# Layer norms: running sums of all feature groups on VectorE, one product with ones on TensorE

## The chip, the cores and the metric

The kernel runs on one core of one Trainium2 chip. The metric is the device time of one execution in microseconds (us), lower is better. A measurement of this kernel tells about 0.2% (5.5 us) from no change.

## What is computed

Two layers of a streaming encoder. A prompt of 512 tokens and a sample of 32 tokens run side by side as 544 columns; features (1024 of them) lie on the partitions in 8 groups of 128. Each layer is four blocks, each closed by a layer norm over the features of a token:

```python
def layer_norm(x, g, b):
    xf = x.astype(jnp.float32)
    mu = jnp.mean(xf, -1, keepdims=True)
    var = jnp.mean(jnp.square(xf - mu), -1, keepdims=True)
    return ((xf - mu) * lax.rsqrt(var + EPS) * g + b).astype(x.dtype)

def trunk_layer(x, ...):
    x = layer_norm(ALPHA * x + 0.5 * swiglu(x, lw['w_ffn1_in'], lw['w_ffn1_out']), g[0], b[0])
    mix, ... = token_mixing(x, ...)
    x = layer_norm(ALPHA * x + mix, g[1], b[1])
    x = layer_norm(ALPHA * x + memory_attend(x, mem_k, mem_v, lw['mem_w_q'], lw['mem_w_o']), g[2], b[2])
    x = layer_norm(ALPHA * x + 0.5 * swiglu(x, lw['w_ffn2_in'], lw['w_ffn2_out']), g[3], b[3])
```

So there are eight norms, four in each layer. The other outputs (caches, states, memory keys and values) are copies of intermediates.

## The kernel before

**Numbers.** Products are made of high and low parts. A value x is split into XH (rounded to the fp32r format) and XL = x - XH, a weight likewise into WH and WL; a product is XH*WH + XL*WH + XH*WL, three passes over 272 columns. A product of plain fp32 operands (those with `ONES`, a part of the constants tile CST) is one instruction that the profile records as two.

**Weights.** SyncE streams 450 chunks of 128x1024 through five slots. ScalarE makes WH of each (`convert`, called in order by `hi_to`), GpSimd or, inside the feed-forward blocks, VectorE makes WL (line 477 is GpSimd's). TensorE returns a slot with `w_used`.

**Output projections.** The last matrix of a block has 8 output groups m, each of two halves h of 272 tokens. Groups 0 to 5 are computed whole. `residual` (L1754) adds a group to the residual stream Y, adds Y to the running sum YS and, after ScalarE has squared it, SQ to QS. YS and QS are the tiles LNT 0 and 1, MEAN and RSTD are LNT 2 and 3, SQ are LNT 4 and 5.

**Groups 6 and 7** are the end of the block (`proj_end`, L737). TensorE computes half 0 of group 6, half 0 of group 7, then the half 1 of both (`second_half`, L635), so that the norm of half 0 runs beside the products of half 1. For the sum over the features of a token, TensorE multiplies by a matrix of ones, which also spreads the result over all partitions: `norm_sums` (L612) does so for YS and QS as they stand after group 5, split into high and low parts (`SUMS_`), and `norm_last` (L621) adds Y and SQ of groups 6 and 7 for one half, four fp32 products. The parts come from ScalarE (`sums_hi`, L1375) and VectorE (L1808 to L1812).

**VectorE in `layer_norm`** (L1764) then runs `residual_last(0)`, `head(0)` (mean and variance out of PSUM) and a hand-written order of 16 steps g, one for each half and group: `mul` (times RSTD), `sub` (minus MEAN) of the step two further on, `lo` (makes XL of the step before and raises `x_ready`). `residual_last(1)` stands at g = 2, `head(1)` at g = 6, ahead of `lo(0,6)`. ScalarE applies gain and bias (two activations for each step, one makes XH), and has `square_last(1)` behind its third step and a weight conversion behind its fourth.

**TensorE meanwhile** goes into the next block's `quad` (L530): four output groups at once, feature group c by feature group c as `x_ready` allows; for half 0 three outputs at first, the fourth from c = 4 on. `norm_last(l, i, 1)` is called between c = 3 and c = 4. Then half 1 follows, four outputs for each c. A quad follows seven of the eight norms.

Semaphores that the change touches: `st_kr`, `st_ck`, `st_pool` count the stores of three small outputs out of tiles that are written again later; VectorE waits for them at L2161, L2250 and L2289, ScalarE at L1495.

Of the kernel before, what the change touches and what calls it, by code (L numbers as in the profile page):

```python
# [20 lines left out]
F32 = mybir.dt.float32  # L21
# [132 lines left out]
def build(nc, io):  # L154
    with ExitStack() as ctx:
# [37 lines left out]
        SUMS_ = nc.alloc_sbuf_tensor_at("SUMS", [128, 4 * T], F32R, offset=LN0)  # L193
        ONESR = place("ONESR", 128, F32R)
# [120 lines left out]
        def ch(c, h):  # L315
# [9 lines left out]
                 "group_end h_ready ff_sum ff_hi ff_lo ff_mm ff_part ff_copy y_upd y_sq q_add sums_ok sums_hi stats_ready half_mm y_last sq_last st_s st_q st_rd var rstd ln_d y_fin "  # L325
# [6 lines left out]
                 "st_pool st_ck st_kr st_gla st_mem st_y waited").split()  # L332
# [149 lines left out]
        def _(pe):  # L482
# [129 lines left out]
            def norm_sums(n):  # L612

                pe.wait_ge(S["stats_ready"], n + 1)
                for i in (0, 1):
                    for h in (0, 1):
                        out = PS[:, 4 + 2 * i + h, 0:TH]
                        mm(out, ONESR[:, :], SUMS_[:, (2 + i) * T + h * TH:(2 + i) * T + (h + 1) * TH], True, False)
                        mm(out, ONESR[:, :], SUMS_[:, i * T + h * TH:i * T + (h + 1) * TH], False, False)

            def norm_last(l, i, h):  # L621

                for g, m in enumerate(SPLIT[i]):
                    pe.wait_ge(S["y_last"], split(l, i, h, g))
                    r = mm(PS[:, 4 + h, 0:TH], ONES, Yf[:, ch(m, h)], False, m == KC - 1)
                r.then_inc(S["st_s"], 1)
                for g, m in enumerate(SPLIT[i]):
                    pe.wait_ge(S["sq_last"], split(l, i, h, g))
                    r = mm(PS[:, 6 + h, 0:TH], ONES, SQ[m % 2][:, hs(h)], False, m == KC - 1)
                r.then_inc(S["st_q"], 1)  # L630
# [106 lines left out]
            def proj_end(l, name, n, parts, bank):  # L737
# [3 lines left out]
                norm_sums(n)  # L741
# [502 lines left out]
        def _(act):  # L1244
# [35 lines left out]
            for l in range(L):  # L1280
# [94 lines left out]
                def sums_hi(n):  # L1375
                    act.wait_ge(S["sums_ok"], n + 1)
                    f(SUMS_[:, 2 * T:4 * T], LN_[:, 0:2 * T], ACT.Copy).then_inc(S["sums_hi"], 1)

# [33 lines left out]
                def proj_out(l, c0, n):  # L1412
                    most = L * CHUNKS - 1 - l * CHUNKS
                    hi_to(min(c0 + 4, most))
                    for m in range(KC - 2):
                        square(n, m)
                        if m == KC - 3:
                            sums_hi(4 * l + n)
                        hi_to(min(c0 + m + 5, most))
# [1276 lines left out]
```

## Time and profile before

| | |
|---|---|
| median of 3 runs | 2773.28 us (2772.4 to 2774.2) |
| profiled execution | 2772.52 us, span 2770.7 us |
| TensorE busy | 99% |
| VectorE busy | 65% |
| ScalarE busy | 42% |
| GpSimd busy | 20% |
| TensorE clock granted | 0.998 of full |

The span runs from the first to the last instruction of the core. PE is TensorE, DVE VectorE, ACT ScalarE, POOL GpSimd, SP SyncE. A timeline row gives start, duration, engine, line, operation, output <- inputs, shape and count, and in brackets the idle time ahead of it and what ended it. Rows that stand together in time are merged (x2, x8). Matmuls overlap: one of 272 columns shows 0.29 us but the next starts 0.126 us behind it. Operations recorded through a helper all carry the helper's line (L487 for matmuls, L1743 for tensor_tensor, L1746 for scalar_tensor_tensor, L1246 for activations), so they are told apart by their tiles: `Y,CST` is a product of Y with ones, `LNT,CST` one of SQ with ones, `XL<-Y,XH` is `lo`, `Y<-Y,LNT` is `sub` or `mul`.

### The profile page before, as it was taken

The page shows a single profiled execution, that of the slowest core. Times are in us where ns is not written, and L with a number is a line of the kernel's source. Part 1 is how long each engine was busy: PE and PEld are TensorE (multiplying, and loading weights), DVE is VectorE, ACT ScalarE, POOL GpSimd, SP SyncE. Part 2 cuts the span into 40 slices and gives each one's busy share as a digit, 9 for nine tenths or more (in the row PEclk, how much of TensorE's full clock was granted, in tenths as well). Part 3 has the DMA queues.
Part 4 walks back from the last instruction along what each step waited for, and adds up shares of the span by engine and source line. Part 5 has one row for each costly group of instructions (what it writes and reads, how often), then busy time and mean ns, then how long its engine had stood idle before and what let it go on. Part 6 is the DMA issues. An engine that isn't in the chain of part 4 may idle for free.

```text
span 2770.7 us, 53831 instructions
## 1 busy us (share of the span) xinstructions
PE 2741.7 (99%) x21690; PEld 2647.3 (96%) x21690; DVE 1800.5 (65%) x2826; ACT 1160.6 (42%) x1800; POOL 543.2 (20%) x227
## 2 busy tenths in 40 slices
PE   8999999999999999999999999999999999999998
PEld 8999999799999899999999999987999998999997
DVE  6777665655436478777587776666554274777775
ACT  4343354522335353433454334544223353634343
POOL 0000133134372220000300001331443722100002
PEclk9999999999999999999999999999999999999999
DMA  4333322132362123333323332221323621233322
GB/s 158 104 93 92 100 86 87 31 92 87 93 213 76 46 82 94 93 99 92 92 88 99 92 99 92 82 84 40 90 88 100 206 69 54 80 97 92 93 99 71
DMA packets 75771, 257.95 MB, mean 93 GB/s; under 512 B 10704, under 2 KB 15696, under 8 KB 74256
## 3 DMA queue, kind: packets, MB, share of 16 engines
q1 hardware_dynamic: 68432, 240.66, 28.4%
q10 hardware_dynamic: 7104, 13.94, 1.4%
q8 instruction: 173, 2.83, 0.4%
q14 instruction: 62, 0.51, 0.1%
HBM read 246.70 MB, written 7.87 MB: 92 GB/s over the span
## 4 chain that ended last, share of the span: by engine, by line
PE 92%; DVE 3%; DVEq 2%; issue 1%; ACT 1%; DMA 0%; ACTq 0%; PEldq 0%
PE PS L487 91%; DVEq L1823 1%; DVE Y L1743 1%; PE PS L886 1%; ACT LNT L1246 0%; DVE O L1746 0%; PE PS L1184 0%; DVE XL L1743 0%; DVE LNT L1746 0%; DVEq L2215 0%; DVE P L2223 0%; DVE LNT L1784 0%; DVEq L2423 0%; DMA WR<-in_w 0%; ACTq L1540 0%
## 5 line engine op out<-in xcount | busy, mean ns | idle before, releaser
L477 POOL TENSOR_TENSOR WL<-WR,WH 128x1024 fp32r<-128x1024 f32 x223 | 543.0, 2447 | 2185.4 <-ACT WH L1246 2185.4
L487 PE MATMUL PS<-XH,WH 128*128 128x272 f32 x2464 | 598.1, 292 | 10.2 <-DVE XL L1743 9.6
L487 PE MATMUL PS<-XL,WH 128*128 128x272 f32 x2464 | 587.8, 289 | 0.0
L1246 ACT ACTIVATE WH<-WR 128x1024 fp32r<-128x1024 f32 x450 | 464.6, 1052 | 199.4 <-DMA WR<-in_w 169.2
L487 PEld LDWEIGHTS PS<-XH,WH 128*128 128x128 f32 x2464 | 425.2, 188 | 19.3 <-issue 9.8
L487 PEld LDWEIGHTS PS<-XL,WH 128*128 128x128 f32 x2464 | 426.2, 189 | 0.8 <-issue 0.5
L487 PE MATMUL PS<-XH,WL 128*128 128x272 f32 x2464 | 426.5, 288 | 0.0
L1246 ACT ACTIVATE LNT<-PS 128x272 f32<-128x272 f32 (+4 forms) x318 | 142.7, 454 | 568.3 <-PE PS L487 553.2
L487 PEld LDWEIGHTS PS<-XH,WL 128*128 128x128 f32 x2464 | 354.1, 188 | 0.4
L487 PE MATMUL PS<-HH,WH 128*128 128x272 f32 x1408 | 298.5, 289 | 0.0
L487 PE MATMUL PS<-HL,WH 128*128 128x272 f32 x1408 | 297.4, 288 | 0.0
L1743 DVE TENSOR_TENSOR WL<-WR,WH 128x1024 fp32r<-128x1024 f32 x227 | 277.2, 1224 | 7.8 <-ACT WH L1246 0.7
L1743 DVE TENSOR_TENSOR LNT<-LNT,PS 128x272 f32<-128x272 f32 (+1 forms) x232 | 126.4, 545 | 192.5 <-PE PS L487 175.6
L487 PEld LDWEIGHTS PS<-HL,WH 128*128 128x128 f32 x1408 | 225.6, 189 | 0.2
L487 PEld LDWEIGHTS PS<-HH,WH 128*128 128x128 f32 x1408 | 224.9, 188 | 0.2
L1746 DVE SCALAR_TENSOR_TENSOR Y<-PS,Y 128x544 f32<-128x544 f32 (+1 forms) x176 | 117.3, 670 | 152.9 <-PE PS L487 152.1
L487 PE MATMUL PS<-HH,WL 128*128 128x272 f32 x1408 | 206.6, 288 | 0.0
L487 PEld LDWEIGHTS PS<-HH,WL 128*128 128x128 f32 x1408 | 188.3, 188 | 0.0
L1743 DVE TENSOR_TENSOR LNT<-LNT 128x272 f32<-128x272 f32 (+1 forms) x216 | 137.5, 637 | 20.9 <-issue 15.8
L487 PE MATMUL PS<-TX,WH 128*128 128x272 f32 x576 | 150.7, 290 | 0.2
L1246 ACT ACTIVATE SH<-SR 128x1536 fp32r<-128x1536 f32 x72 | 107.2, 1489 | 104.2 <-DVE SR L1743 104.2
L487 PE MATMUL PS<-TL,WH 128*128 128x272 f32 x576 | 150.3, 290 | 0.0
(273 smaller groups left out, 5047.7 us busy)
## 6 DMA issues: line engine op xcount, KB each, us to landing
WR<-in_w SPq DMA_DIRECT2D x450, 512.0 KB, 3.7
MRAW<-in_mem ACTq DMA_DIRECT2D x2, 1024.0 KB, 5.0
MKs<-in_memk_in ACTq DMA_DIRECT2D x2, 1024.0 KB, 6.2
MVs<-in_memv_in ACTq DMA_DIRECT2D x2, 1024.0 KB, 9.9
out_mem_k<-MKp ACTq DMA_DIRECT2D x2, 1024.0 KB, 6.4
out_mem_v<-MVp ACTq DMA_DIRECT2D x2, 1024.0 KB, 8.6
out_y<-Y SPq DMA_DIRECT2D x3, 544.0 KB, 3.0
Y<-in_x ACTq DMA_DIRECT2D x2, 544.0 KB, 7.0
```

What stands on the lines that cost most here:

```text
L477: pool.tensor_tensor(WL[s][:, :], WR[s][:, :], WH[s][:, :].bitcast(F32), ALU.subtract).then_inc(lo_ready[s], 1)
L487: return pe.matmul(out, lhsT, rhs, start=start, stop=stop, skip_group_check=True)
L886: pe.transpose(PS[:, 3 * e + bank, o + (i - kb) * 128:o + (i - kb + 1) * 128], p[:, po:po + 128], IDENT)
L1246: return act.activation(out, in_, func, **kw)
L1743: return ve.tensor_tensor(out, a, b, op)
L1746: return ve.scalar_tensor_tensor(out, a, sc, b, op0, op1)
L1823: ve.drain()
```

## The change

`norm_sums`, `sums_hi`, the tiles `SUMS` and `ONESR` and their semaphores go. VectorE adds Y and SQ of groups 6 and 7 to YS and QS itself, half by half, and TensorE forms each half's two sums with one fp32 product each. For half 0 the adds stand between the residuals of groups 6 and 7 and ahead of `head(0)`; for half 1 they stand at steps g = 3 and g = 4. Three store semaphores are merged into `st_small`, which is waited for with its full count of 112 in a layer.

```diff
@@ -190,8 +190,6 @@
         YS, QS, MEAN, RSTD = LNT[0], LNT[1], LNT[2], LNT[3]
         SQ = LNT[4:6]
 
-        SUMS_ = nc.alloc_sbuf_tensor_at("SUMS", [128, 4 * T], F32R, offset=LN0)
-        ONESR = place("ONESR", 128, F32R)
         UW = 2 * HIST + T
         UQ = HIST + NP_
         W0 = at[0]
...
@@ -609,25 +607,12 @@
                         for i in tiles:
                             one(i, 1, c, w_used[(j0 + i) % SLOTS] if c == KC - 1 else None)
 
-            def norm_sums(n):
-
-                pe.wait_ge(S["stats_ready"], n + 1)
-                for i in (0, 1):
-                    for h in (0, 1):
-                        out = PS[:, 4 + 2 * i + h, 0:TH]
-                        mm(out, ONESR[:, :], SUMS_[:, (2 + i) * T + h * TH:(2 + i) * T + (h + 1) * TH], True, False)
-                        mm(out, ONESR[:, :], SUMS_[:, i * T + h * TH:i * T + (h + 1) * TH], False, False)
-
             def norm_last(l, i, h):
 
-                for g, m in enumerate(SPLIT[i]):
-                    pe.wait_ge(S["y_last"], split(l, i, h, g))
-                    r = mm(PS[:, 4 + h, 0:TH], ONES, Yf[:, ch(m, h)], False, m == KC - 1)
-                r.then_inc(S["st_s"], 1)
-                for g, m in enumerate(SPLIT[i]):
-                    pe.wait_ge(S["sq_last"], split(l, i, h, g))
-                    r = mm(PS[:, 6 + h, 0:TH], ONES, SQ[m % 2][:, hs(h)], False, m == KC - 1)
-                r.then_inc(S["st_q"], 1)
+                pe.wait_ge(S["pair_sum"], 2 * (4 * l + i) + h + 1)
+                mm(PS[:, 4 + h, 0:TH], ONES, YS[:, hs(h)], True, True).then_inc(S["st_s"], 1)
+                pe.wait_ge(S["pair_sq"], 2 * (4 * l + i) + h + 1)
+                mm(PS[:, 6 + h, 0:TH], ONES, QS[:, hs(h)], True, True).then_inc(S["st_q"], 1)
 
             def of(h, tiles):
                 return [(i, [outs[h]], first, last) for i, outs, first, last in tiles]
@@ -738,7 +723,6 @@
                 for m, (j, tiles) in zip((6, 7), parts):
                     pe.wait_ge(*bank(m))
                     part(l, j, of(0, tiles), S["half_mm"])
-                norm_sums(n)
                 second_half(l, n_of[name], parts)
 
             def proj_rest(l, name, n, H, Lo, start):
@@ -1372,10 +1356,6 @@
                         act.wait_ge(S["q_add"], summed(l, i, m))
                         f(SQ[m % 2][:, hs(h)], Yf[:, ch(m, h)], ACT.Square).then_inc(S["sq_last"], 1)
 
-                def sums_hi(n):
-                    act.wait_ge(S["sums_ok"], n + 1)
-                    f(SUMS_[:, 2 * T:4 * T], LN_[:, 0:2 * T], ACT.Copy).then_inc(S["sums_hi"], 1)
-
                 def layer_norm(n, j, c0):
                     last = n == 4 * L - 1
@@ -1414,8 +1394,6 @@
                     hi_to(min(c0 + 4, most))
                     for m in range(KC - 2):
                         square(n, m)
-                        if m == KC - 3:
-                            sums_hi(4 * l + n)
                         hi_to(min(c0 + m + 5, most))
 
                 ffn_in(l, "f1", 2 * l)
@@ -1465,20 +1443,20 @@
-                act.dma_start(io["krope"][l], KR[64:96, 0:T]).then_inc(S["st_kr"], 16)
+                act.dma_start(io["krope"][l], KR[64:96, 0:T]).then_inc(S["st_small"], 16)
-                    act.dma_start(io["ckv"][l][:, c * T:(c + 1) * T], CK[:, c * NK:c * NK + T]).then_inc(S["st_ck"], 16)
+                    act.dma_start(io["ckv"][l][:, c * T:(c + 1) * T], CK[:, c * NK:c * NK + T]).then_inc(S["st_small"], 16)
-                                  U[:, c * UW + NP_:c * UW + NP_ + HIST]).then_inc(S["st_pool"], 16)
+                                  U[:, c * UW + NP_:c * UW + NP_ + HIST]).then_inc(S["st_small"], 16)
-                                  U[:, (c + 1) * UW - HIST:(c + 1) * UW]).then_inc(S["st_pool"], 16)
+                                  U[:, (c + 1) * UW - HIST:(c + 1) * UW]).then_inc(S["st_small"], 16)
...
@@ -1492,8 +1470,7 @@
                 for c in (0, 1):
                     pool_hi(c)
                 hi_to(win + 15)
-                act.wait_ge(S["st_pool"], (l + 1) * 64)
-                act.wait_ge(S["st_ck"], (l + 1) * 32)
+                act.wait_ge(S["st_small"], (l + 1) * 112)
 
 
                 for t in range(4):
@@ -1768,8 +1745,8 @@
                 last = n == 4 * L - 1
                 first = l * SPLITS[4] + SPLITS[i]
 
-                def residual_last(h):
-                    for g, m in enumerate(SPLIT[i]):
+                def residual_last(h, g0=0, g1=2):
+                    for g, m in list(enumerate(SPLIT[i]))[g0:g1]:
                         if h == 0:
                             ve.wait_ge(S["half_mm"], first + g + 1)
                         else:
@@ -1777,6 +1754,16 @@
                         settle(ve)
                         y = Yf[:, ch(m, h)]
                         stt(y, PS[:, 2 * pair(NAME[i], m)[0] + h, 0:TH], scale, y, ALU.mult, ALU.add).then_inc(S["y_last"], 1)
+
+                def add_y(h, m):
+                    ve.drain()
+                    return tt(YS[:, hs(h)], YS[:, hs(h)], Yf[:, ch(m, h)], ALU.add)
+
+                def add_sq(h, m):
+                    ve.wait_ge(S["sq_last"], split(l, i, h, m - 6))
+                    settle(ve)
+                    ve.drain()
+                    return tt(QS[:, hs(h)], QS[:, hs(h)], SQ[m % 2][:, hs(h)], ALU.add)
 
                 def head(h):
                     ve.wait_ge(S["st_s"], 2 * n + h + 1)
@@ -1805,12 +1792,12 @@
                     settle(ve)
                     tt(XL[:, ch(c, h)], Yf[:, ch(c, h)], XH[:, ch(c, h)].bitcast(F32), ALU.subtract).then_inc(S["x_ready"], 1)
 
-                ve.drain().then_inc(S["sums_ok"], 1)
-                ve.wait_ge(S["sums_hi"], n + 1)
-                settle(ve)
-                tt(SUMS_[:, 0:2 * T], LN_[:, 0:2 * T], SUMS_[:, 2 * T:4 * T].bitcast(F32),
-                   ALU.subtract).then_inc(S["stats_ready"], 1)
-                residual_last(0)
+                residual_last(0, 0, 1)
+                add_y(0, 6)
+                add_sq(0, 6)
+                residual_last(0, 1, 2)
+                add_y(0, 7).then_inc(S["pair_sum"], 1)
+                add_sq(0, 7).then_inc(S["pair_sq"], 1)
                 head(0)
 
                 steps = [(h, c) for h in (0, 1) for c in range(KC)]
@@ -1828,6 +1815,12 @@
+                    if g == 3:
+                        add_y(1, 6)
+                        add_y(1, 7).then_inc(S["pair_sum"], 1)
+                    if g == 4:
+                        add_sq(1, 6)
+                        add_sq(1, 7).then_inc(S["pair_sq"], 1)
@@ -1852,7 +1845,6 @@
-            ve.tensor_copy(ONESR[:, :], ONES)
@@ -2158,7 +2150,7 @@
-                ve.wait_ge(S["st_ck"], (l + 1) * 32)
+                ve.wait_ge(S["st_small"], (l + 1) * 112)
@@ -2247,7 +2239,7 @@
                 maxima(0, 0)
                 maxima(0, 1)
                 queries(1)
-                ve.wait_ge(S["st_pool"], (l + 1) * 64)
+                ve.wait_ge(S["st_small"], (l + 1) * 112)
                 ve.wait_ge(S["v_mm"], l * 5 + 5)
                 settle(ve)
                 up(4, 3, 128)
@@ -2286,7 +2278,7 @@
                    blocks(B[:, 0:NP_], 128), ALU.subtract)
                 tt(KD[:, NP_:T], B[:, T - 1:T].to_broadcast([128, NS]), B[:, NP_:T], ALU.subtract)
                 ve.drain().then_inc(S["kd_sub"], 1)
-                ve.wait_ge(S["st_kr"], (l + 1) * 16)
+                ve.wait_ge(S["st_small"], (l + 1) * 112)
                 ve.wait_ge(S["gv_mm"], l + 1)
                 settle(ve)
                 ve.tensor_copy(VT[:, 0:1024].rearrange("p (b t) -> p b t", b=2), PS[:, 6:8, :])
```

## Rows read from the trace of the kernel before

**Rows 1.** The page, busy time of each engine (us, share of the span, instructions).

```profile
PE 2741.7 (99%) x21690; PEld 2647.3 (96%) x21690; DVE 1800.5 (65%) x2826; ACT 1160.6 (42%) x1800; POOL 543.2 (20%) x227
```

**Rows 2.** TensorE's waits: who for whom, us in total, times, longest.

```profile
PE PS L487 <- DVE XL L1743: 9.6, 9, 7.8
```

**Rows 3.** Timeline of TensorE around the first norm and the quad behind it.

```profile
375.19 1.18 PE L487 MATMUL PS<-SUMS,ONESR 128*128 128x272 f32 x8
...
376.95 1.08 PE L487 MATMUL PS<-Y,CST 128*128 128x272 f32 x4
377.86 1.08 PE L487 MATMUL PS<-LNT,CST 128*128 128x272 f32 x4
...
384.04 0.28 PE L487 MATMUL PS<-XH,WH 128*128 128x272 f32 x1
...
386.64 0.39 PE L487 MATMUL PS<-XH,WH 128*128 128x272 f32 x1 [0.19 <-DVE XL L1743]
...
389.11 1.08 PE L487 MATMUL PS<-Y,CST 128*128 128x272 f32 x4
...
395.74 0.40 PE L487 MATMUL PS<-XH,WH 128*128 128x272 f32 x1
```

**Rows 4.** Matmuls by form over the span: count, busy us, mean ns.

```profile
L487 PE MATMUL PS<-Y,CST 128*128 128x272 f32 x64 | 17.6, 395 | 0.0
...
L487 PE MATMUL PS<-SUMS,ONESR 128*128 128x272 f32 x64 | 9.4, 289 | 0.0
```

**Rows 5.** Timeline of VectorE over the same stretch.

```profile
375.50 0.44 DVE L1746 SCALAR_TENSOR_TENSOR Y<-PS,Y 128x272 f32<-128x272 f32 x1 [0.71 <-PE PS L487]
378.18 0.44 DVE L1784 TENSOR_SCALAR LNT<-PS 128x272 f32<-128x272 f32 x1 [2.24 <-PE PS L487]
378.70 0.44 DVE L1743 TENSOR_TENSOR LNT<-LNT 128x272 f32<-128x272 f32 x1
...
386.15 0.43 DVE L1743 TENSOR_TENSOR XL<-Y,XH 128x272 fp32r<-128x272 f32 x1
...
387.92 2.99 DVE L1743 TENSOR_TENSOR Y<-Y,LNT 128x272 f32<-128x272 f32 x2
...
395.25 0.43 DVE L1743 TENSOR_TENSOR XL<-Y,XH 128x272 fp32r<-128x272 f32 x1
```

**Rows 6.** Timeline of ScalarE ahead of the squares of groups 6 and 7.

```profile
373.02 1.06 ACT L1246 ACTIVATE WH<-WR 128x1024 fp32r<-128x1024 f32 x1
374.10 1.28 ACT L1396 ACT_TABLE_LOAD   x1
375.39 1.01 ACT L1246 ACTIVATE LNT<-Y 128x272 f32<-128x272 f32 x2
```

**Rows 7.** Timeline of GpSimd, 340 to 400 us.

```profile
347.07 2.40 POOL L477 TENSOR_TENSOR WL<-WR,WH 128x1024 fp32r<-128x1024 f32 x1 [4.24 <-ACT WH L1246]
...
374.16 2.53 POOL L477 TENSOR_TENSOR WL<-WR,WH 128x1024 fp32r<-128x1024 f32 x1 [3.60 <-ACT WH L1246]
388.07 2.54 POOL L477 TENSOR_TENSOR WL<-WR,WH 128x1024 fp32r<-128x1024 f32 x1 [11.38 <-ACT WH L1246]
```

**Rows 8.** Timeline of VectorE, an add of SQ to QS or Y to YS.

```profile
347.69 2.36 DVE L1743 TENSOR_TENSOR LNT<-LNT,Y 128x544 f32<-128x544 f32 x1
```

**Rows 9.** Timeline of VectorE in the last norm, from half 1's residual to its head.

```profile
2754.88 0.44 DVE L1746 SCALAR_TENSOR_TENSOR Y<-PS,Y 128x272 f32<-128x272 f32 x1 [0.24 <-PE PS L487]
2755.41 3.04 DVE L1743 TENSOR_TENSOR Y<-Y,LNT 128x272 f32<-128x272 f32 x7
2758.37 0.43 DVE L1784 TENSOR_SCALAR LNT<-PS 128x272 f32<-128x272 f32 x1
```

**Rows 10.** The last pool store (issue, median us to landing) and VectorE's copy at L2165.

```profile
454.54 0.45 ACTq L1480 DMA_DIRECT2D out_pool_s<-U  x1
...
out_pool_s<-U ACTq DMA_DIRECT2D x4, 7.5 KB, 3.8
...
463.01 0.93 DVE L2165 COPY LNT<-KR 64x672 f32<-64x672 f32 x2
```

More of the change, by code:

```diff
@@ L324, in build @@
         names = ("const_in small_in x_in0 x_in1 x_in2 x_in3 x_hi x_ready mem_in mem_hi mem_ready "
-                 "group_end h_ready ff_sum ff_hi ff_lo ff_mm ff_part ff_copy y_upd y_sq q_add sums_ok sums_hi stats_ready half_mm y_last sq_last st_s st_q st_rd var rstd ln_d y_fin "
+                 "group_end h_ready ff_sum ff_hi ff_lo ff_mm ff_part ff_copy y_upd y_sq q_add half_mm y_last sq_last pair_sum pair_sq st_s st_q st_rd var rstd ln_d y_fin "
                  "caches_in gla_in pooled pool_mm pool_hi pool_lo kr_ready krp_ok krot_mm "
@@ L331, in build @@
                  "cmem_in mk_hi mk_lo cqh_mm cqh_hi cqh_ok cq_hi csc_mm cmx_ok cexp_ok cp_ok cpt_mm cpt_d cpv_mm cpv_hi cpv_lo "
-                 "st_pool st_ck st_kr st_gla st_mem st_y waited").split()
+                 "st_small st_gla st_mem st_y waited").split()
         S = {n: sem(n) for n in names}
```

## The prediction

> **What bounds the kernel now.** I read the page first: TensorE is busy for 99% of the span at full clock, VectorE for 65%, so work taken from TensorE's queue is time unless something else then ends last [rows 1]. The list of waits comes second: TensorE waits for VectorE's `XL` 9 times, 9.6 us in all, of which 7.8 us is the start of the kernel [rows 2]. The other eight waits are short, and they all lie just behind a norm. So third, TensorE's timeline around the first of the eight norms [rows 3]. I count from 375.19, the end of half 0 of group 7, and call it zero. The eight `SUMS` products and six products of half 1 take 1.76 us, 0.126 each, so `norm_sums` costs 1.0 us. The four fp32 products of `norm_last(0)` begin at +1.76 and +2.67, 0.455 us each, and end at +3.58. The rest of half 1 (42 products, 5.27 us) ends at +8.85, where the next `quad` begins. That quad stalls at its third feature group (+11.45) and at its seventh (+20.55). The same pattern returns behind all seven norms that a quad follows. The stall is small, but it says that TensorE sits exactly on VectorE's chain of `mul`, `sub`, `lo`: the seventh group's `lo` starts at +20.06, takes 0.43, and TensorE goes on at +20.55 [rows 3, 5]. From the first `mul` on that chain has no gap of note. It is the second bound, with almost no slack, and the change gives it more work.
>
> **TensorE's work, removed.** `norm_sums` goes, 8 products, 1.0 us; of 8 fp32 products for a norm (2 groups, 2 halves, sums and squares) 4 stay, so 1.82 us goes. That is 2.84 us for a norm, 22.7 us for eight [rows 3, 4]. It is the whole possible gain.
>
> **Half 0: adds in front of TensorE.** Now TensorE reaches `norm_last(0)` at +0.75 (six products) and must wait for VectorE's `add_y(0,7)`. In the new order VectorE does group 6 (residual, `add_y`) early, since the subtraction into `SUMS` is gone, and then stands in `add_sq(0,6)`, which waits for ScalarE's square. That square comes behind the table load and began at +0.20, lasting 0.43: ready at +0.63 [rows 6]. The table load comes behind the conversion of a weight at -2.17, which is paced by its transfer in the rows before, so I don't let it move. Queued behind the waiting add are group 7's residual (possible from +0.31 [rows 5]), `add_y(0,7)`, and through `y_last` the second square.
>
> Here something more is in the way. GpSimd converts a weight from -1.03 to +1.50 [rows 7]. A VectorE operation with both inputs in SBUF that begins inside such a conversion ends only behind it: at 347.69 one takes 2.36 us and ends 0.58 behind the GpSimd operation that began at 347.07, while the undisturbed 272-column one at 378.70 takes 0.44; the 272-column `sub` in the pair at 387.92 (2.99 us) ends 0.30 behind the one at 388.07 [rows 5, 7, 8]. Adds of `QS` and `SQ` are of that kind, residuals read PSUM and are not. So `add_sq(0,6)` ends near +1.79 (GpSimd's undisturbed 2.40 us, 0.30 behind it, a little more at one norm where it starts later), the residual runs +1.70 to +2.14, `add_y(0,7)` +2.22 to +2.66, TensorE's sum +2.72 to +3.17, `add_sq(0,7)` +2.74 to +3.18, TensorE's square sum +3.24 to +3.70. Against +3.58 before: TensorE has won nothing, its 1.93 us of removed work here is now a wait. The mean was formed at +2.99 for a sum that had left TensorE at +2.67, 0.32 behind it; it now starts at 3.17 + 0.32 = +3.49, and the whole chain of half 0 is 0.5 us later. Bounds: without the GpSimd block `add_sq(0,6)` would end at +1.1, the mean come at +2.83, the chain 0.16 earlier; with GpSimd later, as at the second norm, up to 0.9 later.
>
> The Trainium skill (SBUF — State Buffer, section SBUF: two separate sides) speaks against the change here: VectorE's two-SBUF-input operations and GpSimd take one shared port pair as an exclusive lock, whichever starts first, and the other fully blocks. By that rule the half costs +0.5, without it -0.16; the rows named above agree with the rule.
>
> **Half 1: four adds in the chain that bounds.** Two `add_y` enter behind `lo(0,2)`, two `add_sq` behind `lo(0,3)`, each behind a `drain`. Operations of this width behind a drain follow each other by 0.52 (378.18, 378.70 [rows 5]), so they cost 4 x 0.525 = 2.1 us, all ahead of `lo(0,6)`. The seventh group's `XL` was ready at +20.49; it comes at 20.49 + 0.5 + 2.1 = +23.1.
>
> Does TensorE itself come later still? The third group is ready at +11.9 (`lo` at +10.96 plus 0.43 plus 0.5). Then the two `add_y` and GpSimd's next conversion (at +12.88 before, +13.4 now, since ScalarE's conversion follows its fourth chunk) meet `sub(0,6)` or `lo(0,3)`. Before, `lo(0,3)` slipped through ahead of it; now it ends 0.30 behind it, near +16.2. TensorE, through with the third group at +13.1, stalls 3.1 us. Fourth group to +17.4, `norm_last(1)` 0.9 (the squares' add is ready by +17.3), then by the old trace 6.63 - 1.82 = 4.8 us more from there to the seventh group (389.11 to 395.74 is 6.63 with the four fp32 products in it and a stall of 0.3) [rows 3]: about +23.1. Both paths meet at +23.2, against +20.55: **2.65 us later at each of seven norms**, 18.6 us. Behind that point TensorE takes 1.5 us for a group and VectorE about 1.2 (0.52 + 2 x 0.35), as before, so nothing is given back.
>
> **The last norm.** No quad and no GpSimd behind it. With `add_y` not blocked half 0 runs: residual from +0.31, `add_y(0,7)` to +1.27, sum from +1.33, square sum to +2.31 instead of +3.58, so TensorE gains 1.27 us, half 1's residual comes at 2753.6 instead of 2754.88. But from there to the head lay 3.49 us of VectorE's own work without a wait (2758.37 [rows 9]), now with four adds 5.6: head at 2759.2, 0.9 us later, and the outputs follow it.
>
> A second rule of the Trainium skill (VectorE: DVE Perf Modes, The DRAIN you can't avoid) says that the pipe is emptied after every operation anyway. By it the explicit drains are free and the adds cost less, which is rival C. The trace differs: in the row of seven operations (3.04 us) the four `mul` stand behind drains, which by 0.525 each and 0.44 for the last leaves 0.34 for each undrained one [rows 9].
>
> **Edits at nothing.** ScalarE's `sums_hi` (1.1 us) and VectorE's `SUMS` subtraction lay beside group 7's products and end nobody's wait. The merged semaphore `st_small` makes the copies into `KT` wait for the pool stores too: the last is issued at 454.54 and lands 3.8 us later, 458.8; VectorE comes there at 463.01 [rows 10]. If stores were 4 us slower it would cost. The later waits on it are passed by then.
>
> **Sum.** 18.6 + 0.9 = +19.5 us on the profiled execution's 2772.5 us (span 2770.7 and 1.8 around it): 2792.0. That execution is 0.8 us under the median of the runs shown; I keep 2792.
>
> **Rivals.** (A) The gain survives: TensorE's 2.84 us a norm is time, 2773 - 22 = 2750. It needs VectorE's chain to have about 3 us of slack behind a norm; the stalls of [rows 2, 3] say 0. (B) GpSimd's conversion does not meet the half-0 add (it starts or ends earlier): seven times -0.16 + 2.1 = 1.95, +13.6 + 0.9, 2787. (C) An explicit drain costs VectorE nothing here, since the operations depend on each other: adds of 0.34, seven times 0.5 + 1.4 = 1.9 and 0.2 for the last, 2786. (D) More is lost: half 0 is 0.9 later everywhere, and the second conversion also catches an add between `lo(0,3)` and TensorE's square sum, 0.4: seven times 3.4, 2797. (E) A wash: VectorE's adds fall into time in which GpSimd blocks it anyway, or in which TensorE is still at the fourth group, and the rest of the 2.84 us pays for them: 2773.
>
> **How the numbers follow.** Forecast 0.50, A 0.05, B 0.18, C 0.08, D 0.12, E 0.07. A measurement of this kernel tells about 0.2% (5.5 us) from no change. Forecast, B, C and D are slower by more than that, 0.88; E is the same, 0.07; A faster, 0.05. The range runs from under C to above D, 2784 to 2798, and leaves out A and E. The point from which the sign turns: the four adds plus the change of half 0 must cost less than the slack of `XL`'s seventh group, and that slack is zero in all seven quads.
>
> **What the new profile would show.** TensorE's gap ahead of the first `LNT,CST` product some 2 us long, with `add_sq(0,6)` recorded at over 1 us; a long TensorE wait for `XL` (about 3 us) in each quad, total waits for `XL` of 30 us or more; TensorE busy 23 us less; the head of half 1 2.6 us later counted from zero. Wrong would be: `add_y(0,7)` ending by +2.0 (then B), adds spaced by 0.35 (C), a seventh group before +20.5 (A or E).

## The result, and the profile after

| | kernel before | changed kernel |
|---|---|---|
| median, us | 2773.0 (4 runs, 2772.4 to 2774.2) | 2807.3 (4 runs, 2805.1 to 2810.5) |
| ratio | 1 | 1.0123 (1.0111 to 1.0135) |
| profiled execution, us (its span) | 2772.5 (2770.7) | 2810.5 (2808.7) |
| mean granted clock of TensorE | 0.998 | 0.990 |

The change costs 34 us. The forecast was +19.5 us, 2792, with a range that ended at 2798. The sign was right, and the size missed by 15 us, outside the range. The profiled execution is the slowest of the four, 3.2 us above the median, so its distances sum to 38 us and not to 34.

The page of the changed kernel, busy times, and under them TensorE's row of its 40 slices and the granted clock:

```profile
PE 2740.1 (98%) x21562; PEld 2642.5 (94%) x21562; DVE 1826.4 (65%) x2881; ACT 1154.5 (41%) x1792; POOL 541.3 (19%) x227
...
PEclk9999999999999999999999999999999999999998
```

TensorE executes 128 matmuls fewer than in [rows 1], and still it is busy for only 1.6 us less, where 23 us were announced. A busy engine that does less work in the same time is a slower engine; that line asks for a look at the clock. The slices are 70 us wide and hide it, so finer ones come below.

TensorE's waits in the changed kernel (who for whom, us in total, times, longest):

```profile
PE PS L485 <- DVE XL L1720: 31.8, 14, 7.2
PE PS L485 <- DVE LNT L1720: 17.2, 12, 2.6
```

Against [rows 2], the waits for `XL` have grown by 22 us, and the wait of the two sums for `YS` and `QS` (`LNT`) is new.

TensorE's timeline around the first norm, where half 0 of group 7 ends at 375.45 (375.19 in [rows 3]); that is zero again:

```profile
378.15 1.29 PE L485 MATMUL PS<-LNT,CST 128*128 128x272 f32 x4 [1.79 <-DVE LNT L1720]
...
387.49 0.39 PE L485 MATMUL PS<-XH,WH 128*128 128x272 f32 x1 [0.54 <-DVE XL L1720]
...
391.96 0.60 PE L485 MATMUL PS<-XH,WH 128*128 128x272 f32 x1 [3.08 <-DVE XL L1720]
392.35 0.43 PE L485 MATMUL PS<-XL,WH 128*128 128x272 f32 x1
392.58 0.43 PE L485 MATMUL PS<-XH,WL 128*128 128x272 f32 x1
...
394.17 1.53 PE L485 MATMUL PS<-LNT,CST 128*128 128x272 f32 x4
395.33 0.49 PE L485 MATMUL PS<-XH,WH 128*128 128x272 f32 x1
395.66 0.29 PE L485 MATMUL PS<-XL,WH 128*128 128x272 f32 x1
```

The stall ahead of the fourth group is there, at +16.51 (announced: +16.2). What was not announced is behind it: the products start 0.226 us apart instead of 0.126, up to 395.3.

VectorE over the same stretch:

```profile
376.40 0.81 DVE L1720 TENSOR_TENSOR LNT<-LNT 128x272 f32<-128x272 f32 x1 [2.67 <-ACT LNT L1230]
377.13 0.43 DVE L1723 SCALAR_TENSOR_TENSOR Y<-PS,Y 128x272 f32<-128x272 f32 x1
377.65 0.44 DVE L1720 TENSOR_TENSOR LNT<-LNT,Y 128x272 f32<-128x272 f32 x1
378.22 0.44 DVE L1720 TENSOR_TENSOR LNT<-LNT 128x272 f32<-128x272 f32 x1
379.03 0.44 DVE L1771 TENSOR_SCALAR LNT<-PS 128x272 f32<-128x272 f32 x1 [0.36 <-PE PS L485]
...
387.52 0.96 DVE L1720 TENSOR_TENSOR LNT<-LNT,Y 128x272 f32<-128x272 f32 x2
388.57 2.98 DVE L1720 TENSOR_TENSOR Y<-Y,LNT 128x272 f32<-128x272 f32 x2
391.48 0.43 DVE L1720 TENSOR_TENSOR XL<-Y,XH 128x272 fp32r<-128x272 f32 x1
392.00 0.96 DVE L1720 TENSOR_TENSOR LNT<-LNT 128x272 f32<-128x272 f32 x2
...
398.93 0.43 DVE L1720 TENSOR_TENSOR XL<-Y,XH 128x272 fp32r<-128x272 f32 x1
```

The first five rows are half 0: the add of group 6's square (0.81 us, GpSimd beside it), group 7's residual, its two adds, and the mean at +3.58 (announced: +3.49). The rows from 387.52 on are the two `add_y` of half 1, the pair of `mul` and `sub` that GpSimd's instruction from 388.91 to 391.25 stretches to 2.98 us, `lo(0,3)`, the two `add_sq`, and `lo(0,6)`.

Where the time is, norm by norm: the distance from half 0's mean of one norm to that of the next, in us.

| | 1 to 2 | 2 to 3 | 3 to 4 | 4 to 5 | 5 to 6 | 6 to 7 | 7 to 8 |
|---|---|---|---|---|---|---|---|
| before | 478.48 | 140.82 | 377.25 | 377.58 | 478.19 | 140.96 | 377.25 |
| changed | 482.74 | 145.60 | 382.83 | 382.44 | 485.55 | 145.61 | 381.10 |
| difference | 4.26 | 4.78 | 5.58 | 4.86 | 7.36 | 4.65 | 3.85 |

To these 35.3 us come 0.85 ahead of the first mean and 1.8 behind the last one. The last mean itself comes earlier after the end of its group 7 (+2.22 instead of +3.00), so the last distance of the table hides 0.8 us that stand behind it. So the loss lies where the forecast put it, behind seven norms, but it is 5 us at each and not 2.65.

### The profile page after: what moved, and what is told of

Read it like the earlier page. It is cut to its first block, busy times and chain, and to the rows that moved or that the text cites. A ratio compares the mean times of both kernels' runs of the same rounds, so it can differ in the third digit from the quotient of the medians.

```text
span 2808.7 us, 53702 instructions
## 1 busy us (share of the span) xinstructions
PE 2740.1 (98%) x21562; PEld 2642.5 (94%) x21562; DVE 1826.4 (65%) x2881; ACT 1154.5 (41%) x1792; POOL 541.3 (19%) x227
## 4 chain that ended last, share of the span: by engine, by line
PE 90%; DVE 3%; DVEq 2%; DMA 2%; issue 1%; ACT 1%; ACTq 0%; POOL 0%; SPq 0%; PEldq 0%
PE PS L485 89%; DMA WR<-in_w 2%; DVE Y L1720 1%; DVEq L1765 1%; PE PS L870 1%; ACT LNT L1230 1%; DVE LNT L1720 0%; DVE XL L1720 0%; DVEq L1759 0%; DVE O L1723 0%; ACT L1376 0%; DVEq L1810 0%; PE PS L1168 0%; DVEq L2207 0%; DVEq L2415 0%
## 5 line engine op out<-in xcount | busy, mean ns | idle before, releaser
L485 PE MATMUL PS<-XH,WH 128*128 128x272 f32 x2464 | 605.0, 295 | 31.8 <-DVE XL L1720 31.8
L485 PEld LDWEIGHTS PS<-XH,WH 128*128 128x128 f32 x2464 | 431.1, 191 | 40.5 <-DVE XL L1720 27.4
L1720 DVE TENSOR_TENSOR LNT<-LNT 128x272 f32<-128x272 f32 (+1 forms) x248 | 154.4, 623 | 43.0 <-ACT LNT L1230 21.5
```

Source lines behind the costliest of these rows:

```text
L485: return pe.matmul(out, lhsT, rhs, start=start, stop=stop, skip_group_check=True)
L1720: return ve.tensor_tensor(out, a, b, op)
```

## The clock behind the stall

TensorE's timeline in the quad behind the second norm of the changed kernel, where all of it can be seen:

```profile
871.33 0.28 PE L485 MATMUL PS<-XH,WL 128*128 128x272 f32 x1
874.70 0.59 PE L485 MATMUL PS<-XH,WH 128*128 128x272 f32 x1 [3.09 <-DVE XL L1720]
875.10 0.43 PE L485 MATMUL PS<-XL,WH 128*128 128x272 f32 x1
875.32 0.43 PE L485 MATMUL PS<-XH,WL 128*128 128x272 f32 x1
...
879.82 0.29 PE L485 MATMUL PS<-XL,WH 128*128 128x272 f32 x1
879.94 0.29 PE L485 MATMUL PS<-XH,WH 128*128 128x272 f32 x1
```

And windows over it (stretch, length, TensorE's busy us and instructions, granted clock, share of DMA, GB/s):

```profile
860.00:871.00 11.00, 9.58 (x70) 1.00 0.31 95
871.00:875.00 4.00, 0.91 (x7) 0.74 0.00 0
875.00:880.00 5.00, 5.00 (x20) 0.52 0.01 3
880.00:890.00 10.00, 10.00 (x82) 1.00 0.00 2
```

TensorE stands still for 3.1 us ahead of the fourth group. Within that idle the granted clock falls from 1.00 to 0.50, from 2.4 GHz to 1.2 GHz, and it comes back only near 879.6, after five microseconds of dense products. Matmuls start 0.226 us apart in between. The page hides this: over the span the clock is 0.990. Summed over windows of 4 us, half-clock time is some 13 us in the kernel before, all of it in the end of the kernel, and 60 us in the changed one: 16 in its end and 44 behind the norms. Each of the seven quads has a stretch, some 6.8 us long in five of them and some 3.4 us in the first and the sixth; one more of 3.4 us lies behind the wait ahead of half 0's sums of the sixth norm (2258.7). The Trainium skill (TensorE: Matmul & The Clock Gate, Part 1: The HAM clock gate) describes the same two levels and a return to the low one when TensorE idles; the trace agrees, with 1.00 and 0.50 in these windows. The forecast left it out.

Is it the clock that makes the missing microseconds, or does it only mark a stall that costs them anyway? The runs below separate the two.

## Experiments

Each kernel was timed beside the kernel before. All times are medians in us.

| kernel | median | ratio (interval) |
|---|---|---|
| e_h0: half 0's part alone | 2777.4 | 1.0015 (1.0006 to 1.0025) |
| e_h1: half 1's part alone | 2796.0 | 1.0085 (1.0068 to 1.0102) |
| e_merge: semaphore alone | 2773.1 | 0.9999 (0.9989 to 1.0008) |
| e_fill: changed, 24 fillers | 2797.8 | 1.0088 (1.0072 to 1.0105) |
| e_fill12: changed, 12 fillers | 2795.7 | 1.0080 (1.0063 to 1.0097) |
| e_lo3: changed, fourth weight by VectorE | 2788.0 | 1.0058 (1.0042 to 1.0075) |
| e_lo2: changed, third weight by VectorE | 2804.0 | 1.0114 (1.0097 to 1.0130) |
| e_order0: changed, half 0's squares last | 2799.3 | 1.0094 (1.0077 to 1.0111) |
| e_lo3o: e_lo3 and e_order0 | 2781.5 | 1.0030 (1.0019 to 1.0042) |
| e_mend: e_lo3o, no drains of its own in half 1 | 2776.2 | 1.0009 (1.0000 to 1.0019) |
| e_mend6: e_mend, `lo(0,6)` ahead of `head(1)` | 2782.3 | 1.0032 (1.0020 to 1.0045) |
| e_noadd: changed, nothing added | 2763.6 | 0.9963 (0.9949 to 0.9977) |

**TensorE kept busy in the stall.** Filler products, whose results are thrown away, stand behind the third group:

```diff
                         for i in (0, 1, 2):
                             one(i, 0, c)
+                        if c == 2:
+                            for k in range(24):
+                                mm(PS[:, 1, 0:TH], WH[chunk_at(l, j0)[0]][:, 0:128], H[:, 0:TH], True, True)
```

> The changed kernel with 24 products more in each of the seven quads behind a norm, between its third and fourth feature group, into a PSUM bank that nobody needs at that time (the output is the same). They take 24 x 0.126 = 3.0 us and lie in the 3.2 us stall ahead of the fourth group. Theory C (behind the long stall TensorE is granted half its clock, 0.50 from about 873 to 879.6 in the second quad, and that is the part of the 34 us that the forecast lacked): the clock stays at 1.0, the fourth group and the two fp32 products run at full speed, 2.0 us less at each of seven norms, about 2793. Theory D (the missing 15 us are VectorE's own, its adds and waits cost more than the forecast had): nothing moves, 2807.

> The changed kernel with 12 filler products of 0.113 us on TensorE behind the third group of half 0, half of those of the run with 24, so that TensorE stands still about 1.8 us instead of 3.2 us ahead of the fourth group. The fillers' results are thrown away. Theory C (it is the length of the idle that lowers the granted clock, and 1.8 us is short enough): no stretch at half clock behind a norm, 2797.8 as with 24 fillers. Theory C2 (any idle over 1 us here lowers it at some norms): half-clock stretches at part of the seven norms, 2800 to 2805.

VectorE's work and all waits are the same as in the changed kernel; TensorE only has more to do. It is 9.5 us faster with 24 fillers and 11.6 us with 12. Windows over the second quad of e_fill, columns as before:

```profile
867.00:871.00 4.00, 3.49 (x28) 1.00 0.61 195
871.00:875.00 4.00, 4.00 (x33) 1.00 0.06 23
875.00:879.00 4.00, 3.88 (x28) 1.00 0.00 0
```

So the fall of the clock has a price of its own, at least 10 us of the 15 that are missing. With 12 fillers TensorE still stands still for 1.5 to 1.6 us ahead of the fourth group, and there is no half clock behind that in any quad. The expectation for twelve was wrong in one thing: at three norms (376 to 384, 1004 to 1012 and 1768 to 1772) a half-clock stretch lies at the other wait, the 1.8 to 1.9 us for which TensorE stands still ahead of half 0's sums. So a fall also came at waits of that length, though at most norms it did not. e_fill has two such stretches (at the first and the fourth norm). The fillers' gain therefore understates what the clock costs.

The whole price is seen where a quad has no fall at all. TensorE's first product of the seventh group, in us behind half 0's mean:

| kernel, quads | seventh group begins |
|---|---|
| before | 17.5 to 17.9 |
| forecast (+23.2 less +3.49) | 19.7 |
| e_fill and e_fill12, nine quads without half clock | 19.8 to 19.9 |
| the same, five quads with half clock at half 0's sums | 20.3 to 20.5 |
| changed kernel, first norm | 21.0 |
| changed kernel, the other six | 21.8 to 22.5 |

With the clock up the forecast's quad is met within 0.2 us, although the fillers stand in it. The changed kernel comes there 1.2 us later at the first norm and 2.0 to 2.6 at the six others, 15 us for seven, of the 18.5 by which this profiled execution misses the forecast.

**Each half alone.** In e_h0 only half 0 is done in the new way, in e_h1 only half 1; the other half keeps `norm_sums` and the fp32 products of groups 6 and 7. Both have `st_small`.

```diff
             def norm_last(l, i, h):
+                if h == 1:      # e_h1; h == 0 in e_h0
+                    pe.wait_ge(S["pair_sum"], 4 * l + i + 1)
+                    mm(PS[:, 4 + h, 0:TH], ONES, YS[:, hs(h)], True, True).then_inc(S["st_s"], 1)
+                    pe.wait_ge(S["pair_sq"], 4 * l + i + 1)
+                    mm(PS[:, 6 + h, 0:TH], ONES, QS[:, hs(h)], True, True).then_inc(S["st_q"], 1)
+                    return
```

> Half 0's part of the change alone: adds of groups 6 and 7 on VectorE ahead of head(0) and two fp32 products; half 1 as before with norm_sums and its parts for half 1 only. The head of half 0 comes 0.6 us later (VectorE's add of the square waits for GpSimd's conversion), no adds stand in the chain of the quad, so the fourth group stalls no longer than 0.5 us and the clock stays: 0.6 us at each of seven norms, about 2778. Theory D, if the missing cost sits in half 0: 2785 or more.

> Half 1's part of the change alone: VectorE's four adds at g = 3 and g = 4 and one fp32 product for each of half 1's two sums; half 0 as before with norm_sums and its high and low parts for half 0 only. TensorE has 4 fp32r and 2... of its fp32 products less ahead of half 0's head, so that comes 0.5 us earlier; then 2.1 us of adds: the seventh group 1.6 us later at each of seven norms. The fourth group still meets GpSimd's conversion. With the half clock behind that stall (theory C) 3.3 to 3.6 us a norm, 2773 + 25 = 2798; without any such effect (D) 1.6 us a norm, 2785.

Half 0 costs 4.4 us, half 1 23.0, together 27; the two in one kernel cost 34. Behind the norms the profiled executions have 3.4 and 20 us of half clock, and the changed kernel has 44, so part of what the sum lacks is clock. e_h1 shows the clock's price a second way, within one execution. The stall ahead of the fourth group is the same behind all seven norms, but the clock falls behind five of them and not behind the fourth and the sixth. TensorE's restart behind the second norm and behind the fourth norm of e_h1:

```profile
871.62 0.60 PE L490 MATMUL PS<-XH,WH 128*128 128x272 f32 x1 [3.08 <-DVE XL L1751]
...
1395.43 0.39 PE L490 MATMUL PS<-XH,WH 128*128 128x272 f32 x1 [3.07 <-DVE XL L1751]
1395.66 0.29 PE L490 MATMUL PS<-XL,WH 128*128 128x272 f32 x1
```

and its windows from there:

```profile
872.00:876.00 4.00, 4.00 (x20) 0.65 0.00 0
1396.00:1400.00 4.00, 4.00 (x31) 1.00 0.02 4
```

The norms without the fall lengthen their distance by 1.53 and 1.65 us against before, those with it by 2.75 to 2.95 (and 4.15 at the seventh). That is 1.3 us for a fall whose stretch is some 3.4 us long, as in four of these quads, and 2.5 us at the seventh, where it is 6.8. The seventh group says the same: 19.8 and 19.9 us behind half 0's mean in the two quads without the fall, 20.9 to 21.2 in four, 22.3 in the seventh. The changed kernel has the long stretch in five quads and the short one in two; at these prices that is 15 us again.

**What makes the stall.** The low part of the fourth weight tile behind each norm is formed by VectorE (1.22 us, `WL` 128x1024) instead of by GpSimd, which now skips that tile (2.34 us, and VectorE held meanwhile):

```diff
+                    if g == 5 and not last:
+                        s_, n_ = chunk_at(l, j1 + 3)
+                        ve.wait_ge(hi_ready[s_], n_ + 1)
+                        settle(ve)
+                        tt(WL[s_][:, :], WR[s_][:, :], WH[s_][:, :].bitcast(F32), ALU.subtract).then_inc(lo_ready[s_], 1)
```

> The changed kernel; the low part of the weight chunk that GpSimd converts beside each of the seven quads (2.35 us, starting 0.5 us ahead of lo of the fourth group) is made by VectorE instead, at step g = 5 (1.2 us). Theory L (GpSimd's conversion and VectorE's two-input operations shut each other out): lo of the fourth group is no longer held up, the stall ahead of the fourth group falls from 3.2 to about 1.1 us, VectorE's chain is 1.3 us shorter and the clock does not drop: per norm +4.7 becomes +1.4, about 2783. Rival W (the long operation in the record is something else, and VectorE merely gets 1.2 us more work): 2807 + 7 x 1.2 = 2815.

It is 19.3 us faster than the changed kernel, from one instruction in each norm; the clock's price is in that. VectorE of e_lo3, to be held against the rows from 387.52 on above:

```profile
387.22 0.96 DVE L1720 TENSOR_TENSOR LNT<-LNT,Y 128x272 f32<-128x272 f32 x2
388.27 0.79 DVE L1720 TENSOR_TENSOR Y<-Y,LNT 128x272 f32<-128x272 f32 x2
388.98 0.43 DVE L1720 TENSOR_TENSOR XL<-Y,XH 128x272 fp32r<-128x272 f32 x1
...
391.27 1.22 DVE L1720 TENSOR_TENSOR WL<-WR,WH 128x1024 fp32r<-128x1024 f32 x1
```

The `mul` and `sub` pair takes 0.79 us instead of 2.98, so `lo(0,3)` comes 2.5 us earlier (0.3 of it was won ahead of these rows) and TensorE's stall ahead of the fourth group is 0.90 us instead of 3.1. The head of half 1 comes 14.91 us behind that of half 0 instead of 16.40. The clock stays up behind that stall in all seven quads; its one fall lies at the 1.8 us wait ahead of half 0's sums of the seventh norm. This profiled execution is the fastest of the four (2785.2); the others have a lower mean clock (0.996 to 0.994 against 0.997) and are 2.2 to 5.5 us longer, so the median probably holds more such falls.

The same for the third tile, whose conversion lies next to half 0; the new subtraction stands between `add_y(0, 6)` and `add_sq(0, 6)`.

> The changed kernel with the low part of the third weight tile behind each norm formed by VectorE between add_y(0,6) and add_sq(0,6) instead of by GpSimd. In the changed kernel GpSimd's subtraction ran from 374.53 to 376.91 and add_sq(0,6), begun at 376.40, took 0.81 us instead of 0.44 and ended 0.30 us behind it. Theory L (VectorE waits for GpSimd's instruction to end, and then nothing else is late): add_sq(0,6) takes 0.44 us, the new subtraction of about 0.97 us fits in the 2.67 us in which VectorE waited for the square, MEAN comes 0.37 us earlier, total 2804. Theory M (the added subtraction is in the chain): 2807 to 2812.

The median is 3.3 us lower, what theory L had (2804), but the intervals of the two kernels overlap, and the half-clock stretches differ too (34 against 44 us behind the norms). The time alone so does not show what the lock at half 0 is worth; its mechanism is in the rows. VectorE of e_lo2:

```profile
374.42 1.23 DVE L1720 TENSOR_TENSOR WL<-WR,WH 128x1024 fp32r<-128x1024 f32 x1 [0.89 <-ACT WH L1230]
376.22 0.44 DVE L1720 TENSOR_TENSOR LNT<-LNT 128x272 f32<-128x272 f32 x1 [0.58 <-ACT LNT L1230]
```

`add_sq(0,6)` is back at 0.44 us from 0.81 and the mean comes at 378.48 instead of 379.03, while the subtraction lies in time in which VectorE waited for ScalarE's square.

**The order in half 0.**

```diff
                 residual_last(0, 0, 1)
                 add_y(0, 6)
-                add_sq(0, 6)
                 residual_last(0, 1, 2)
                 add_y(0, 7).then_inc(S["pair_sum"], 1)
+                add_sq(0, 6)
                 add_sq(0, 7).then_inc(S["pair_sq"], 1)
```

> The changed kernel with half 0's additions in another order: both last residuals and both additions to YS first, then the two additions to QS, so that VectorE's wait for ScalarE's square (add_sq(0,6) began after 2.67 us of idle at 376.40 in the first norm) no longer stands ahead of residual and add_y(0,7). Theory O (what the half-0 part costs is that wait, and it is on the chain): head(0)'s MEAN comes 0.6 to 0.9 us earlier at each of 8 norms, so 4 to 7 us less than the changed kernel's 2807: about 2801. Theory N (the square of the seventh group is what head(0) waits for in any order, since TensorE's sum of squares needs it and the VARIANCE follows MEAN closely): within 2 us of 2807.

> The changed kernel with two of the three edits of the mended one (2776.2): VectorE forms the fourth weight tile's low part, and half 0's squares are added last. Half 1's four additions still have a drain each (0.52 us apiece). It lies between 2788.0 (the weight edit alone) and 2776.2 (all three). Theory A (each term is what the forecast's rows give): half 0's order gives 1.0 us a norm less what the eighth lacks, 2781, and the drains the other 5. Theory B (the drains are cheap, 0.1 us each): 2778 or below. Theory C (the order is hidden, the drains are everything): 2787.

It brings 8.0 us on the changed kernel and 6.5 us on e_lo3 (2788.0 to 2781.5): the wait for the square of group 6 had held group 7's residual. Both numbers hold some clock. In e_order0 it falls behind five norms instead of seven, and e_lo3o shows no half clock ahead of its end, where e_lo3 has the falls named above. Where neither of the last two has one, at four distances between norms, the order is worth 0.65 to 0.8 us a norm.

**The drains, and all mended.** In e_mend the adds of half 1 are spread over three steps of the loop and use the drain with which each step begins:

```diff
+                    if g == 5:
+                        add_sq(1, 7, True).then_inc(S["pair_sq"], 1)
...
                     if g == 3:
-                        add_y(1, 6)
-                        add_y(1, 7).then_inc(S["pair_sum"], 1)
+                        add_y(1, 6, True)      # True: no drain ahead of it
                     if g == 4:
-                        add_sq(1, 6)
-                        add_sq(1, 7).then_inc(S["pair_sq"], 1)
+                        add_y(1, 7, True).then_inc(S["pair_sum"], 1)
+                        add_sq(1, 6, True)
```

> The changed kernel with three things mended together: half 0's squares added last; the low part of the fourth weight tile of each group of three behind a norm by VectorE instead of GpSimd (that alone gave 2788.0); and half 1's four additions spread over three steps of the loop, behind drains that are there anyhow, instead of 4 x 0.52 us with a drain each. Theory A (the loss is the additions and their waits in VectorE's chain, times a clock that falls behind the long stall): 2788 less 0.7 us a norm for the drains (5) less 0.6 us a norm for half 0 (4) = 2779, and no stretch at half clock behind a norm. Theory B (TensorE's own savings of 2.84 us a norm come back once the additions meet nothing): 2770 or below. Theory C (the drains and half 0's order weigh nothing): 2788.

It comes to 2776.2, between theories A (2779) and B (2770) and nearer to A, and half-clock time is 16 us, all in the end of the kernel. VectorE of e_mend:

```profile
388.58 0.44 DVE L1720 TENSOR_TENSOR LNT<-LNT,Y 128x272 f32<-128x272 f32 x1
388.94 0.43 DVE L1720 TENSOR_TENSOR LNT<-LNT 128x272 f32<-128x272 f32 x1
389.45 0.79 DVE L1720 TENSOR_TENSOR Y<-Y,LNT 128x272 f32<-128x272 f32 x2
```

Two adds without a drain start 0.36 us apart, across a drain the next operation starts 0.51 behind; against e_lo3o that is 5.3 us for the kernel, with the adds of half 1 also spread over one step more; neither has half clock behind a norm. The best version of the change so measures 0.1% above the kernel before (0 to 0.2%), so within what can be told from no change.

**A step too far.** The subtraction that TensorE's seventh group waits for is formed ahead of half 1's head:

```diff
-                    if g and not last:
+                    if g and g != 7 and not last:
                         lo(*steps[g - 1])
...
                     if g == 6:
+                        if not last:
+                            lo(*steps[6])
                         head(1)
```

> The kernel of the run before it in this list with one step more: XL of the seventh group of half 0 formed ahead of half 1's head instead of behind it. In the changed kernel that XL came at 398.93 us while its XH was ready at 395.4, so TensorE's seventh group could begin up to 3 us earlier; the head of half 1 comes about 0.9 us later (a wait for ScalarE and one 0.43 us subtraction). Theory A (the stall at the seventh group is what is left of the loss): 1 to 2 us less a norm, 8 to 14 us below the kernel without this step. Theory B (the eighth group, whose XL still stands behind the head of half 1, becomes the stall): within 3 us of it, and up to 0.9 us a norm worse.

It is 6 us slower than e_mend, at the bad end of theory B. `lo(0,6)` comes 2.2 us earlier, 15.25 us behind half 0's head, but half 1's head 1.4 us later, and TensorE's waits for `XL` rise from 13.8 to 20.9 us.

**The semaphore.**

> The kernel before with one part of the change alone: the three semaphores of the small stores joined to one, so that ScalarE and VectorE wait for all seven stores instead of for some. Theory (this part is free, as forecast): 2773, within 0.1%. Rival (a store that lands late holds ScalarE before the mixing stage and with it the weight conversions of the second layer, and makes part of the unexplained 2 us between the fifth and the sixth norm): 2775 or more, and that distance is 1.5 us or more longer than before's 478.19 us.

It is free: 2773.1, and the distance from the fifth to the sixth norm stays at 478.1 us.

**What there was to gain.** Nothing is added, TensorE sums once:

```diff
-                add_y(0, 6)
-                add_sq(0, 6)
+                ve.drain()
...
-                add_y(0, 7).then_inc(S["pair_sum"], 1)
-                add_sq(0, 7).then_inc(S["pair_sq"], 1)
```

and likewise in half 1; TensorE waits for `y_last` and `sq_last` instead of `pair_sum` and `pair_sq`.

> The changed kernel without its additions: VectorE does not add feature groups 6 and 7 and their squares to the running sums (so the mean and the variance are formed of six groups of eight, and the outputs are other numbers), while TensorE sums once as in the changed kernel, waiting for the last residual and the last square as before. This shows what TensorE's own saving of 2.84 us a norm is worth if VectorE gets no new work. Theory S (as forecast: behind the norm VectorE's chain sets when TensorE's groups can start, so TensorE's saving is mostly turned into waiting): only what the earlier head of half 0 gives, up to 1.0 us a norm, so 2765 to 2773. Theory T (TensorE's time is the bound, and the saving counts in full once nothing is added): 2773 less 8 x 2.84 = 2750.

It is 10.0 us faster than the kernel before, where TensorE has 22.7 us less to do: a little under theory S (2765 to 2773) and far from T. Its outputs are other numbers, since two groups are missing from the sums. TensorE's waits in e_noadd:

```profile
PE PS L485 <- DVE XL L1720: 16.6, 16, 7.6
```

Against 9.6 us in [rows 2] the waits for `XL` take 7 us of the saving back; the rest that is lost was not followed. What stays appears at half 0's head, 1.2 us earlier at the first norm (377.01 against 378.18). So even free adds would have brought only 10 us, because VectorE's chain is the second bound.

## Why the prediction was right in sign and wrong in size

- **TensorE sits on VectorE's chain, its saving becomes waiting.** Right. e_noadd puts a number on it: less than half of 22.7 us is gained even with no new work for VectorE. Rivals A and E are gone.
- **Half 0.** Right in its mechanism, with the wait for the square and GpSimd's hold on the add, and nearly in size: TensorE's gap 1.79 us (announced some 2), the mean at +3.58 (announced +3.49). `add_sq(0,6)` is recorded with 0.81 us, not over 1: it began late, at +0.95, and its end at +1.76 is what counted (+1.79). The terms named for that end sum to -1.03 + 2.40 + 0.30 = +1.67; that +1.79 came so near is a little luck, since GpSimd began at -0.92. The rows of e_lo2 and e_order0 confirm the two parts. Rival B is gone.
- **Half 1's adds.** Each pair with drains takes 1.05 us, 2.1 for four, as said. The drains are not free: e_mend is faster by 5.3 us, and rival C is gone. The conversion did catch `lo(0,3)`, and the stall came with 3.08 us (announced 3.1).
- **The step that failed** is the one behind it: "Fourth group to +17.4, `norm_last(1)` 0.9 [...] then by the old trace 6.63 - 1.82 = 4.8 us more", and from it "2.65 us later at each of seven norms". Durations from the old trace, all at full clock, were taken for work that now stands behind a 3 us idle, and no term stood for the clock. At the first norm the fourth group's nine products took 2.21 us instead of 1.13, from 391.96 to 394.17, and the four fp32 products 1.16 instead of 0.91. With the stall 0.3 later, `norm_last(1)` ends at +19.88 instead of +18.3, and the seventh group begins at +24.6 instead of +23.2. VectorE's `XL` for it was ready at +23.9, and there is no wait recorded in front of that group: with the lower clock TensorE itself ends last there, and the sentence "both paths meet" no longer holds. At the other six norms, five of them with a stretch of half clock twice as long, the delay is larger: 15 us for all seven, against 9.5 and 11.6 that the fillers measured with falls of their own left in. In the quads where the clock stayed up the seventh group came as forecast (19.8 to 19.9 us behind the mean, forecast 19.7).
- **The rest.** Between the fifth and the sixth norm the profiled execution loses some 2 us more than elsewhere. In that stretch ScalarE waits longer for one weight, and TensorE then waits for ScalarE:

```profile
1881.12 1.06 ACT L1230 ACTIVATE WH<-WR 128x1024 fp32r<-128x1024 f32 x1 [5.74 <-DMA WR<-in_w]
1883.58 0.40 PE L485 MATMUL PS<-QH,WH 128*128 128x272 f32 x1 [1.38 <-ACT LNT L1230]
```

  The first wait was 4.15 us at that place before, and the second had not been there. No run was made on why that transfer landed late; e_merge shows that it is not the semaphore. Nor is it the same in every version: e_fill loses as much there (6.1 us on this distance, 2.8 to 3.6 on those before the last) with that transfer in time, and stands 1.07 us at 1853.6 for a weight of GpSimd's; e_order0 and e_fill12 have about 1 us of it or none. So this part stays open.
- **The last norm.** Right. Counted from its own zero (2745.71 before, 2782.68 now) the head of half 1 comes at +13.65 instead of +12.66, 1.0 us later (announced 0.9); the 1.8 us behind the last mean are this and the 0.8 us by which that mean comes earlier.
- **Rival D** had a time nearer than the forecast, but not by D's mechanism: half 0 was not 0.9 later, and no conversion caught an `add_sq` of half 1.
- **The range.** It took in the bounds of each priced operation, and none for a change of TensorE's own speed. A term that is missing is not covered by bounds on those that are there.

## What to carry to other kernels

Where a change makes an engine wait in the middle of dense matmuls, price what runs behind the wait anew, at both levels of the granted clock, and read the clock in windows of a few microseconds: the mean over the span fell by only 0.008 here, and the price was some 15 us of the profiled execution's 38; 10 to 12 came back with the fillers. Where two engines share the bound, work taken from one is worth only what the other's chain leaves (10 of 22.7 us here), and every operation moved into that chain is paid in full. Before adding to such a chain, look for what else stretches it: an instruction of GpSimd that meets it, a wait for ScalarE that queues a ready operation behind it, a drain that a neighbour already has; these three were worth 31 us of the 34 that the change lost, with the clock's share in them.

## What the runs showed of the hardware that was not expected

- The same idle did not always lower the clock. Behind 2.9 to 3.1 us it fell in all seven quads of the changed kernel and in five of seven of e_h1 and of e_order0. At the 1.7 to 1.9 us ahead of half 0's sums it fell at three norms of e_fill12, two of e_fill and one each of e_lo3 and the changed kernel, and not at most others; behind the 0.9 us of e_lo3's fourth group and the 1.5 to 1.6 us of e_fill12's it did not. What decides it was not found. At half clock products of 272 columns start 0.226 us apart instead of 0.126. One stretch lasts about 6.8 us (872.9 to 879.8), of which 1.8 us are still idle; others last about half as long, and cost about half as much (1.2 to 1.3 us against 2.4 to 2.5 in e_h1).
- Work that is thrown away made the kernel faster: 7 x 12 products on the engine that is busy for 98% of the span, 11.6 us less.
- Twelve fillers did no worse than twenty-four (2795.7 and 2797.8, the intervals overlap), so here the idle need not be closed, only shortened.
